# A hybrid encoder block on 8 cores: 28 products of ones ahead of the first projection in place of 20 and 4, and inverse sums ahead of a weight's split in the last attention step

## The edit

`keep_busy(WARM)` makes 14 calls in place of 10, so 28 products in place of 20, before the first one that waits for data. `keep_busy(FILL)` between the two halves of tile k=0 is taken out with its 4 products, so that 28 stand where 24 stood in all. In the last attention step (i = 7) `inverse(i)` stands ahead of the low part of unit 42 on DVE, where it stood behind it.

```diff
-WARM, FILL = 10, 2
+WARM = 14
@@ DVE, the attention steps
                 if i < STEPS - 1:
                     split_lo(U_G + 2 * i + 2)
                 y_low(i - 1)
+                inverse(i)
                 if i == STEPS - 1:
                     split_lo(U_G + 2 * i + 2)
-                inverse(i)
                 if i + 1 < STEPS:
@@ PE, tile k=0
                             for tile in tiles:
                                 pe.matmul(ps[:, tile, :], x_tile(0, tile)[1], wh, start=False, stop=False)
-                            if not half:
-                                keep_busy(FILL)
                         continue
```

## What the kernel has to compute

```python
h = rms_norm(x, g_pre)
proj = h @ w_in                      # 1024 -> 5376 columns
qa, ka, va, za, qb, kb, vb, zb, gl = jnp.split(proj, IN_SPLITS, axis=-1)
ya = chunked_relbias_attention(qa, ka, va, rel_bias)       # 8 heads, 9 chunks of 64 keys
yb = sliding_window_gqa_sinks(qb, kb, vb, sinks)           # 8 query heads, 2 kv heads, 2 chunks
ya = ya * jax.nn.silu(za)
yb = yb * jax.nn.silu(zb)
gates = jax.nn.sigmoid(gl).reshape(b, s, 2, D_MODEL)
merged = gates[:, :, 0] * (ya @ w_branch_a) + gates[:, :, 1] * (yb @ w_branch_b)
return x + rms_norm(merged @ w_out, g_post)
```

## Where the time went without the edit

| what | us |
|---|---|
| median of 3 runs | 260.25 (259.38 to 260.48) |
| profiled execution, device time | 260.84 |
| its span on the slowest core (core 7) | 258.9 |
| spans of the eight cores | 256.1 to 258.9 |
| PE busy | 250.5 (97%) |
| DVE busy | 169.3 (65%) |
| ACT busy | 134.2 (52%) |

### Profiler output for the unedited kernel

The page is one execution under the profiler, slowest core; times in us unless marked ns, Lnnn a source line. Parts: engine busy times, 40 slices in busy tenths (PEclk is TensorE's granted clock), DMA queues, the critical chain, the costliest instruction groups (busy, mean ns, idle before and its releaser), DMA issues.

```text
span 258.9 us, 4131 instructions; the slowest of 8 cores (256.1 to 258.9 us)
## 1 busy us (share of the span) xinstructions
PE 250.5 (97%) x1616; PEld 210.5 (81%) x1616; DVE 169.3 (65%) x333; ACT 134.2 (52%) x236; POOL 22.1 (9%) x22
## 2 busy tenths in 40 slices
PE   7999999999999999999999999999999999999990
PEld 6788888988888888888888788788888788787880
DVE  1677052715523888776999977877885646876564
ACT  3474844404321655755568667767765644343531
POOL 2000020000000199600000000000000000000000
PEclk9999999999999999999999999999999999999997
DMA  6999985999949955576521642220007998451004
GB/s 159 291 338 329 350 305 183 163 149 192 276 116 241 344 184 208 162 187 216 163 84 32 213 167 84 81 81 3 0 3 208 310 337 325 141 161 65 4 0 162
DMA packets 13188, 45.42 MB, mean 175 GB/s; under 512 B 1504, under 2 KB 2016, under 8 KB 13040
## 3 DMA queue, kind: packets, MB, share of 16 engines
q1 hardware_dynamic: 11808, 39.33, 46.8%
q10 hardware_dynamic: 1360, 5.82, 10.6%
HBM read 44.07 MB, written 4.22 MB: 186 GB/s over the span
## 4 chain that ended last, share of the span: by engine, by line
PE 88%; DMA 5%; DVE 3%; issue 2%; ACT 1%; SPq 0%; POOLq 0%; POOL 0%; DVEq 0%; ACTq 0%
PE ps L871 16%; PE ps L873 15%; PE ps L872 15%; PE ps L885 13%; PE ps L886 6%; PE ps L937 4%; PE ps L978 3%; DMA w_raw<-w 3%; DMA xt_raw<-xt 2%; PE ps L889 2%; PE ps L1054 2%; PE ps L1060 2%; PE ps L1057 2%; PE ps L947 1%; PE ps L888 1%
## 5 line engine op out<-in xcount | busy, mean ns | idle before, releaser
L525 DVE TENSOR_TENSOR w_lo<-w_raw,w_hi 128x1024 fp32r<-128x1024 f32 x56 | 68.3, 1224 | 20.9 <-ACT w_hi L338 20.6
L338 ACT ACTIVATE w_hi<-w_raw 128x1024 fp32r<-128x1024 f32 x56 | 59.1, 1056 | 36.1 <-PE ps L873 32.5
L885 PE MATMUL ps<-act_parts,w_hi 128*128 128x512 f32 x140 | 50.3, 398 | 0.0
L871 PE MATMUL ps<-w_hi,act_parts 128*128 128x512 f32 x120 | 49.0, 409 | 0.0
L873 PE MATMUL ps<-w_hi,act_parts 128*128 128x512 f32 x120 | 46.9, 391 | 0.0
L872 PE MATMUL ps<-w_lo,act_parts 128*128 128x512 f32 x120 | 46.8, 390 | 0.0
L886 PE MATMUL ps<-act_parts,w_lo 128*128 128x256 f32 x140 | 39.3, 281 | 0.0
L885 PEld LDWEIGHTS ps<-act_parts,w_hi 128*128 128x128 f32 x140 | 26.3, 188 | 5.7
L886 PEld LDWEIGHTS ps<-act_parts,w_lo 128*128 128x128 f32 x140 | 26.4, 189 | 0.8
L871 PEld LDWEIGHTS ps<-w_hi,act_parts 128*128 128x128 f32 x120 | 22.5, 188 | 5.1 <-DVE w_lo L525 0.2
L873 PEld LDWEIGHTS ps<-w_hi,act_parts 128*128 128x128 f32 x120 | 22.5, 188 | 4.9
(11 more groups left out here) (144 smaller groups left out, 392.8 us busy)
## 6 DMA issues: line engine op xcount, KB each, us to landing
w_raw<-w SPq DMA_DIRECT2D x56, 512.0 KB, 4.6
x_sq<-x_rows SPq DMA_DIRECT2D x6, 512.0 KB, 16.2
rel_rows<-rel_line ACTq DMA_DIRECT2D x1, 3072.0 KB, 25.6
xt_raw<-xt SPq DMA_DIRECT2D x7, 384.0 KB, 9.5
bias<-rel_rows ACTq DMA_DIRECT2D x1, 2560.0 KB, 14.0
w_raw<-w SPq DMA_DIRECT2D x4, 256.0 KB, 7.3
x_rows<-x_rows SPq DMA_DIRECT2D x2, 512.0 KB, 7.7
out<-out_rows SPq DMA_DIRECT2D x2, 320.0 KB, 2.2
```

What stands on the lines that cost most here:

```text
L338: act.activation(w_hi[:, u % SLOTS, :], w_raw[:, u % RAW_SLOTS, :], ACT.Copy).then_inc(hi_ready, 1)
L525: dve.tensor_tensor(w_lo[:, u % SLOTS, :], w_raw[:, u % RAW_SLOTS, :], as_f32(w_hi[:, u % SLOTS, :]), ALU.subtract).then_inc(lo_ready, 1)
L871: pe.matmul(out_ap, lh, rh, start=start, stop=False)
L885: pe.matmul(out, wh, both, start=(k == 0), stop=False)
```

## Forecast, written ahead of the run

PE bounds the slowest core, by when its tile k=1 starts. Core 7 loses 1.1, 0.4 and 0.4 us, to 257.0; core 0 loses 0.4, to 257.1, the slowest; plus 1.9 gives 259.0 us, range 258.2 to 260.3.

## Timing with the edit

Run time stayed within half a per cent, down by 0.41%.

| what | before | after |
|---|---|---|
| median of 16 runs, us | 260.26 | 259.03 |
| ratio to before, with 95% interval | | 0.9959 (0.9942 to 0.9977) |
| profiled execution, device time | 260.84 | 259.49 |
| spans of its eight cores | 256.1 to 258.9 | 255.9 to 257.7 |

The changed kernel is 0.4% faster, or 1.1 us of 260.3. That is clear of zero, but less than the 0.5% at which the forecast drew its line. On a second chip the same kernel gave 0.9990 (0.9963 to 1.0017), which can't be told from no change (the fifth experiment).

A forecast was written before the change was run, and what follows sets the result against it.

The forecast's parts named there:

- the forecast's own case: All three edits act as forecast: 258.4 to 259.5 us, middle 259.0, chance 0.65.
- The sum: Spans after all edits: core 0 slowest at 257.1, cores 2 and 7 at 257.0; with 1.9 us added, 259.0.
- Part 1, the late rise: Eight more ones at the start keep core 7's PE busy until its clock rises: 1.1 us less, between 0.7 and 1.3.
- the gap ahead of x kept core 7 low: Core 7's PE idled 1.08 us after its ones, waiting for x, and ran the first half at 1.2 GHz.
- The rival that the late core was not in the median: Where no core rises late, only the fill's removal acts: 259.0 again, or 259.3 to 259.7; chance 0.16.
- The term for an early core: Core 2 has x early, so 28 ones delay its first half: 1.0 us later.
- Part 2, the fill: Four ones between the halves of tile k=0 stand on PE's path; removal gives 0.37 to 0.45 us, taken as 0.4.
- the data for tile k=1 is no new bound: At the start of tile k=1 on core 7, the weight is ready at 10.22, ahead of the forecast start at 11.90.
- The wait between the halves: Without the fill, a gap could open before the second half of tile k=0, bounded by the 1.65 us core 0 idled.
- Part 3, the inverse: In step 7, the inverse ahead of unit 42's split ends PE's wait for `rinv_wide`: 0.4 us on core 7, none on core 0.
- The rule that nothing later absorbs: Time lost before tile k=1 starts stays lost to the end: 245.5 to 245.9 us follow that start on four cores.
- The other rivals: A core still misses the rise: 260.6, chance 0.12; ones only hold PE: 262.2, 0.04; it does nothing: 260.2, 0.03.

The follow-up runs named there:

- the fifth experiment: Only the left half of every x row loaded and squared for the norm, against the changed kernel beside it on chip 2: 258.69 (0.9960) against 259.27 (0.9990).

## Looking back

### Why the prediction was right, and where it was not

**The number.** 259.0 was forecast and 259.03 measured, in a range of 258.2 to 260.3, with within 0.5% (0.52) ahead of faster (0.44): 0.9959. The time lies in the forecast's own case, 258.4 to 259.5. That it came so close is in part luck. The sum had its slowest core, core 0, start tile k=1 at 11.56 us with 245.5 us behind it. In the profile after, the slowest core started it at 10.49 and had 247.2 us behind it. One error of 1.1 us and one of 1.7 us the other way nearly cancel. Over the 15 usable executions the slowest core's span has a median of 257.1, as in the sum, but only one of them was profiled, so what held the others is open.

**Part 1, the late rise.** Right in direction: more ones ahead keep the first half from beginning at the lower level, which 14 of 40 cores did with 20 ones and none of 48 with 28, on four chips. So the prediction's sentence that a count tuned on one execution buys nothing in another is not borne out for the clock. A half as slow as that of the earlier trace rows, 3.77 us, is too rare to count: 3 us or more had 2 of 40 with 20 ones and none of 48 with 28. That the gap ahead of x kept core 7 low fits in part: of the 14 with 20 ones, the eleven without a listed wait for x took 3.04 us at most for the half, and with 12 ones and waits of 1.3 to 2.0 us six cores of eight took 3.7 us or more. The part's worth was mis-sized. The step said 1.1 us on the late core and took that core as what sets the median. Alone, the part measured 1.0001 (0.9973 to 1.0029): the late core is rare on some chips (3 of 202 spans of before at 258 or more on chip 4, 19 of 274 on chip 2), and the middle gets 0.4 us later. The rival that the late core was not in the median had 0.16, and on chips 2 and 4 it is closer to what was seen than the forecast.

**Part 1, its cost.** The term for an early core was 1.0 us, from core 2. The median core paid 0.4, since the clock rose among the ones on most cores and the rest of the ones ran at double speed.

**Part 2, the fill.** Forecast 0.4 on every core. The product groups follow each other as forecast, but the median core got only 0.2, and the time 0.5. One step that failed is that the data for tile k=1 is no new bound. It was so on core 7. Cores that start earlier wait for the high part of the first weight: 0.31 us on core 0 of the changed kernel, 0.25 on core 2. Core 4 of the kernel before showed it already, with the cast done at 10.34 and the product behind it at 10.39:

```profile
9.91 0.43 DVE L535 CAST w_hi<-w_raw 128x512 fp32r<-128x512 f32 x1 [1.46 <-DMA w_raw<-w]
10.39 1.65 PE L1054 MATMUL ps<-w_hi,act_parts 128*128 128x512 f32 x6
```

This is not all of the missing 0.2. On the 16 cores profiled with the fill alone taken out, the second half takes 0.1 us more on average, to the start of tile k=1, than the 2.04 us of a core that waits for nothing. The wait between the halves, which the prediction only bounded and the sum left out, came on few cores: 0.46 us on one of those 16, 0.38 us on one of the changed kernel. Where the rest went is open.

**Part 3, the inverse.** Right for what it removes, with 0.3 to 0.4 us per case as forecast; it is rarer than one core per execution, 3 of 40, and what it is worth in the time is not shown.

**The rule that nothing later absorbs.** This is the step that was wrong in kind. The four starts of the earlier trace rows had 245.5 to 245.9 us behind them, and I took that as constant for every start. On core 1 the chain to `diag` ended later than PE came, and 247.2 us followed. It is a second bound of its own, and the change did not bring it: core 3 of the kernel before had 0.07 us to spare, and with the inverse alone moved, so with the start of the kernel before, two cores waited 0.7 and 0.8 us for `diag`. So the slowest core in the profile after was not the one with late x or slow ones, as the sum had it, but the one with a late `diag`, at 257.7 where 257.1 was forecast. The prediction had named this as a sign of being wrong: spans that no longer differ as the starts of tile k=1 do. The cores lie 1.8 us apart, not within 1 us.

**The other rivals.** No core profiled with 28 ones begins its first half at the lower level. That the ones hold PE is seen, 0.4 us on the median core with part 1 alone; that the clock rises only from the real products on is not, since it rose within the ones. 40 ones show that rival's cost without its cause: 259.95.

### What to carry to other kernels

The time of eight cores is the time of the worst one, so an edit is to be judged by the list of all cores' spans: here one part made the usual core 0.4 us later, another made it 0.2 us earlier and left the late cores, and their times alone could hardly be told from nothing. Filler work that keeps TensorE's clock up is free only until the data is there: twelve more products behind that point cost 0.7 us of the time. Before the start of a chain is moved forward, look for the next event that doesn't move with it, here a norm's factor that was ready 38.6 us in, and see whether its use can stand later in the queue instead.

### What the runs showed that was not expected

A few more ones make a large difference to the clock: with 20 of them, 14 of 40 cores began tile k=0 at the lower level, eleven of these with no wait listed between the ones and x, and 8 more products took that to none of 48. The time shows little of it, since 13 of the 14 lost under 1 us. And a load that is not even on the path to the first products, the rows of x for the norm, spread over 1.7 us in its effect between cores of one execution (in the changed kernel's profile `diag` was started at 35.6 us on the first core and at 37.3 on the last, which waited), which is more than the whole change was worth.
